# Merge stage of a hybrid trunk layer: sigmoid ahead of the decays on ScalarE, and the last RWKV norm operations moved behind the score rounds on VectorE

## The reference, cut to what the change touches

The program computes one trunk layer on 128 context and 512 latent tokens (640 in all, model width 1024): a norm, an input projection, four token mixers, their gated sum (the merge), an output projection, and a mixture of 64 experts. The merge sums, over the four branches, a sigmoid gate times the projected branch.

## Time and profile before

| | us |
|---|---|
| median of three executions | 1920.91 |
| lowest and highest | 1915.41 and 1922.47 |
| the profiled execution's own time | 1920.86 |
| span of the profiled execution | 1919.2 |
| mean granted TensorE clock | 0.971 of full speed |

### The profile page before, as it was taken

How to read it: one execution, slowest core, us unless ns; L and a number is a source line. 1 busy time by engine, 2 the same in 40 slices (tenths; PEclk the granted TensorE clock), 3 DMA queues, 4 the chain that set the end, 5 groups by cost and what they waited for, 6 DMA issues and landing times. The chain is left out here.

```text
span 1919.2 us, 27223 instructions
## 1 busy us (share of the span) xinstructions
PE 1794.8 (94%) x9540; PEld 973.1 (51%) x9541; DVE 663.4 (35%) x1057; ACT 325.7 (17%) x599; POOL 559.0 (29%) x703
## 2 busy tenths in 40 slices
PE   6998998999979999999987899999999999999956
PEld 4544555998546655555455344444444444444422
DVE  4015603344776333001278222222222222222237
ACT  1002301322533211000120111111111111111101
POOL 0000002232021101111036344444445444444444
PEclk8998998999999999999987999999999999999989
DMA  9731103000111111511400899999889998899367
GB/s 381 287 132 39 55 22 147 4 7 4 43 41 29 54 34 65 197 55 46 159 22 12 312 370 395 402 395 399 334 328 395 403 396 341 326 395 401 139 248 299
DMA packets 109008, 389.17 MB, mean 203 GB/s; under 512 B 16487, under 2 KB 17095, under 8 KB 108410
## 3 DMA queue, kind: packets, MB, share of 16 engines
q1 hardware_dynamic: 77902, 292.29, 40.2%
q0 software_dynamic: 31024, 95.70, 13.1%
HBM read 342.95 MB, written 44.98 MB: 202 GB/s over the span
## 5 line engine op out<-in xcount | busy, mean ns | idle before, releaser
L2192 PE MATMUL ps_gu_b<-slots,proj 128*128 x1120 | 504.9, 594 | 0.0
L2192 PEld LDWEIGHTS ps_gu_b<-slots,proj 128*128 128x128 f32 x1120 | 204.7, 190 | 239.3 <-issue 239.3
L2091 POOL DMA_INDIRECT proj<-h_dram,idx_b x288 | 277.6, 964 | 77.1 <-issue 67.0
L1257 PE MATMUL ps_merge<-hT_back,merge_ring 128*128 128x512 f32 (+1 forms) x1024 | 285.8, 435 | 14.5 <-ACT merge_gate L1348 11.0
L2176 PE MATMUL ps_y_b<-slots,proj 128*128 x560 | 251.8, 592 | 1.1 <-ACT proj L2226 1.1
L1257 PEld LDWEIGHTS ps_merge<-hT_back,merge_ring 128*128 128x128 f32 x1024 | 159.0, 191 | 141.2 <-issue 136.8
L2280 DVE TENSOR_TENSOR proj<-proj,ps_gu_b 128x256 f32<-128x256 f32 x70 | 29.5, 422 | 515.8 <-ACT proj L2217 515.8
L2176 PEld LDWEIGHTS ps_y_b<-slots,proj 128*128 128x128 f32 x560 | 106.3, 190 | 134.8 <-issue 134.8
L2104 POOL DMA_DIRECT2D y_dram<-proj x70 | 41.2, 588 | 323.5 <-ACT proj L2222 323.5
L617 PE MATMUL ps_in<-hT,w_tiles 128*128 128x128 f32 (+1 forms) x384 | 110.4, 449 | 6.2 <-PEq L110 6.2
L1225 POOL TENSOR_TENSOR merged<-merged,merge_part 128x640 f32<-128x640 f32 x23 | 37.7, 1639 | 227.5 <-DVE merge_part L1421 227.5
(11 more groups left out here) (390 smaller groups left out, 1981.2 us busy)
## 6 DMA issues: line engine op xcount, KB each, us to landing
slots<-we_gate SPq DMA_DIRECT2D x64, 1024.0 KB, 10.3
slots<-we_up SPq DMA_DIRECT2D x64, 1024.0 KB, 12.0
slots<-we_down SPq DMA_DIRECT2D x128, 512.0 KB, 5.3
y_dram<-proj POOLq DMA_DIRECT2D x70, 512.0 KB, 6.9
wmod<-w_mod SPq DMA_DIRECT2D x6, 4096.0 KB, 22.5
merge_ring<-w_merge SPq DMA_DIRECT2D x32, 640.0 KB, 3.9
w_tiles<-w_mix SPq DMA_DIRECT2D x22, 512.0 KB, 3.4
proj<-h_dram,idx_b POOLq DMA_INDIRECT x288, 6.2
```

Of the source, the lines that this page charges most:

```text
L1257: mm = pe.matmul(logit(b)[:, lo:hi], w[:, f % 2, k * P:(k + 1) * P], hT[:, k, lo:hi], start=(k == 0), stop=(k == KD - 1))
L2091: pool.indirect_dma_start(xg[:, b, g * D // Q:(g + 1) * D // Q], None, quarters, bass.IndirectOffsetOnAxis(ap=idx[:, b, g:g + 1], axis=0)) ...
L2192: mm = pe.matmul(ps_gu[:, b, :].rearrange("p (c n) -> p c n", c=2), xT[:, b, k, :], w_gu[:, bass.ds(slot, 1), k // 4, :, k % 4, :].rearran ...
```

```diff
--- before.py
+++ after.py
@@ -1390,10 +1390,10 @@
                     decays(n)
                 for j in range(ROUND_AT, 2 * NF):
                     n, f = j - ROUND_AT, j // 2
+                    if j % 2:
+                        sigmoid(f)
                     if 2 <= n and n + BUF < NR:
                         decays(n + BUF)
-                    if j % 2:
-                        sigmoid(f)
                     if j == TURN_AT:
                         turned(kdtok[:].rearrange("p d t n -> p (d t n)"), kd_mm, kd_out)
                         act.activation(sg, pr[:, GG:GG + 2, :], ACT.Sigmoid).then_inc(o_gate, 1)
@@ -1514,9 +1514,6 @@
                 multiply(1)
                 gates(1)
                 products(0)
-                for c in range(2):
-                    ch.link(dve.tensor_scalar(y[:, c, :], y[:, c, :], m.vec[:, LNW + c:LNW + c + 1],
-                                              m.vec[:, LNB + c:LNB + c + 1], ALU.mult, ALU.add))
                 multiply(2)
                 products(1)
                 dve.wait_ge(zeroed, 2)
@@ -1524,8 +1521,6 @@
                     query(n)
                 for n in range(2, 2 + BUF):
                     start(n)
-                ch.link(dve.tensor_add(y, y, pr[:, R_:R_ + 2, :]))
-                dve.tensor_mul(y, y, pr[:, K_:K_ + 2, :]).then_inc(b_ready, 1)
                 for j in range(ROUND_AT, 2 * NF):
                     n, f = j - ROUND_AT, j // 2
                     if n + 2 < NR:
@@ -1536,6 +1531,12 @@
                         multiply(f)
                     if n < NR:
                         copy(n)
+                    if j == TURN_AT:
+                        for c in range(2):
+                            ch.link(dve.tensor_scalar(y[:, c, :], y[:, c, :], m.vec[:, LNW + c:LNW + c + 1],
+                                                      m.vec[:, LNB + c:LNB + c + 1], ALU.mult, ALU.add))
+                        ch.link(dve.tensor_add(y, y, pr[:, R_:R_ + 2, :]))
+                        dve.tensor_mul(y, y, pr[:, K_:K_ + 2, :]).then_inc(b_ready, 1)
                     if SCAN_AT <= j < SCAN_AT + NT - 1:
                         for d in range(2):
                             state(j - SCAN_AT, d)
```

## The result

| | before | after |
|---|---|---|
| median, us | 1918.41 (seven executions) | 1908.01 (seven executions) |
| lowest and highest, us | 1915.41 and 1922.47 | 1903.33 and 1913.12 |
| ratio, 95% interval | | 0.9946 [0.9934, 0.9959] |
| profiled execution: its own time, span, us | 1920.86, 1919.2 | 1907.3, 1905.7 |
| mean granted TensorE clock | 0.971 | 0.973 |

The kernel is faster by 0.54%, or 10.4 us of 1918.4 (7.9 to 12.7 by the interval). The interval lies clear of 1.

What follows compares the result with a forecast made beforehand. TensorE was taken to set the pace where the change acts, standing only for PSUM buffers. Gains of 3.7 + 0.6 + 6.5 = 10.8 us, passed on whole, gave 1910.5 us, between 1905 and 1917.

Steps and rivals of the forecast that it cites:

- The five waits for the sigmoid: TensorE's tile changes in five odd score rounds: with the sigmoid ahead of the decays, all 6.5 us of waiting go.
- The stand of TensorE before score round 1: TensorE's 7.74 us wait: query products start about 4.1 us earlier but fall wholly beside GpSimd's key products; 3.7 us gained.
- The clock: First TensorE round behind the stand, 3.87 us against 2.32 later: a shorter stand may keep 0.6 us of that.
- The scaling by weight and bias: VectorE operations of about 2.5 us, lying in a wait for ScalarE: removing them gives nothing.
- The moved operations: VectorE's norm operations, now after the last copy beside a half tile of 5.6 us and more: no cost.
- The later decays: ScalarE's decays behind the sigmoid: they end some 2 us later and are read a round later.
- The strongest case against: Late decays and GpSimd contention delay query products; score rounds wait about 1.5 us in ten; 1925 us; chance of slower 0.03.

## Why the prediction was nearly right in sum, and off in three of its terms

**The main cause of the gain.** In the halves between which TensorE does the score rounds of the GLA branch, the merge tiles share one pair of PSUM buffers, so TensorE starts the next tile only when ScalarE has taken the sigmoid of the last. With two decay operations (0.74 us each) and a table load (1.28 us) ahead of that sigmoid, TensorE stood at five tile changes. The waits were unequal, because the decays begin when VectorE has done the subtraction they read: 0.52 us after TensorE's score round began at the first (1.86 us of wait), 0.82 us before it began at the last two (0.52 us of wait). With the sigmoid first, its table is loaded while ScalarE waits for the tile, and it is over during the score round. This order alone took all five waits away: 9.2 us off the whole kernel (6.5 to 11.9; ratio 0.9952 [0.9938, 0.9966]; the medians are 7.5 us apart), and 6.49 us in the merge stage, or 7.68 us once the 1.19 us that the slower clock cost in the profiled execution are taken out. It is the larger part of the 10.4 us of the whole change. Moving VectorE's masked copy (of a round's scores out of PSUM) ahead of its multiplication by the gate instead, with the late sigmoid kept, left the time where it was (ratio 0.9997 [0.9981, 1.0012]): it is TensorE's own wait for the buffer that cost.

**The five waits for the sigmoid, forecast to give 6.5 us, gave 7.7 us.** The mechanism was right, that a sigmoid ahead of the decays is over before TensorE needs its buffer; the size was read from the idle times in the rows alone (1.86 + 1.87 + 1.73 + 0.52 + 0.52). In the trace before, the first of the tiles that waited started 4.19 us after the start of the score round ahead of it (554.81 to 559.00), with a round of 2.32 and an idle time of 1.86; in the trace after, without the wait, the tile starts 2.16 us after the round does (550.99 to 553.15), since matmuls overlap by 0.16 us in the records. The stand cost 4.19 - 2.16 = 2.03 us there, and the tile behind it 5.64 instead of 5.57. That is 0.24 us more than the idle time, 1.2 us in five waits: 6.5 + 1.2 = 7.7.

**The stand of TensorE before score round 1, forecast to shrink by 3.7 us, shrank by 2.8 us.** The prediction held that with two norm operations (1.49 and 2.72 us) gone from ahead of them, VectorE's query products would start 4.1 us earlier and lose only 0.4 us of that to GpSimd, which does its key products (the other factor of the same scores) at that time. They started 3.97 us earlier (6.37 us after the last subtractions began before, 2.40 us after), but went from 4.54 to 5.73 us: 3.97 - 1.19 = 2.78 us. The step that failed is the treatment of the multiplication at 2.72 us. Moved behind the score rounds, where GpSimd was idle, the same operation took 1.49 us, so I put 1.23 us of the 2.72 down to contention with GpSimd's key products. Taking the operation away did not take those away; they passed to the next operation in line. The query products took 1.99 us with the key products held back until they were done. So by these times contention cost VectorE 1.23 + (4.54 - 1.99) = 3.78 us before and 5.73 - 1.99 = 3.74 us after, nearly the same. In the run with the key products held back, TensorE's stand was 1.29 us.

By the Trainium skill's page "SBUF — State Buffer", section "Who interferes with whom", a VectorE instruction with two SBUF inputs contends with a GpSimd instruction that reads SBUF, and one with at most one SBUF input outside the 2-port modes does not. The traces agree: the query products (two SBUF inputs) went from 1.99 to 5.73 us beside the key products, while the masked copy, whose data come from PSUM, took 3.12 us beside them and 3.02 without.

**The clock, forecast to give 0.6 us, gave nothing.** The prediction hoped that a shorter stand would spare part of the slow round. After a stand of 4.95 us the round took 4.00 us, against 3.87 after 7.74 us. The granted clock of 534 to 538 us was 0.57 in the changed kernel, largely at the 1.2 GHz level. It stayed at 1.00 only in the run with the key products held back, where the stand was 1.29 us, and the round took 2.40 us.

**No cost and no gain for the rest, as forecast.** The scaling by weight and bias lay in a wait for ScalarE: with and without it TensorE reached the last matmuls ahead of score round 1 at the same point, 23.47 and 23.46 us behind the tile after the second sigmoid. The prediction gave it about 2.5 us; its two instructions took 1.26 us together, which changes nothing in the sum. The moved operations took 4.3 us behind the last score round's copy, and VectorE still waited 6.85 us after them. The later decays were read without a wait. The strongest case against was that late decays and contention with GpSimd hold up the query products, and these the score rounds. The first half of it came in part: some later query products met GpSimd's work, and four of them took 2.72 to 4.46 us instead of 2.0, where in the kernel before one took 3.25 us and the rest at most 2.42. The second half did not: from score round 2 on no round waited.

**The sum.** Forecast 3.7 + 0.6 + 6.5 = 10.8 us; measured in the stage 2.78 - 0.13 + 7.68 = 10.33 us. A term that was 1.2 us too small and two that were 0.9 and 0.7 us too large nearly cancelled, so that the sum came so close is partly luck. From the 1920.9 us of three executions, 10.8 us less is 1910.1 us, where 1910.5 was stated; the 1908.0 measured lies lower mainly because seven executions put the kernel before at 1918.4 us. With the norm move alone the kernel was 2.9 us faster (0.6 to 5.2; ratio 0.9985 [0.9973, 0.9997]). That interval is too wide to tell 2.8 from 3.7 us; the trace of that run does, with a stretch 2.69 us shorter.

## What to carry to other kernels

On an engine (here ScalarE) that serves both a buffer hand-over and a longer side chain, put first what the bottleneck engine waits for, and look whether a table load can then run inside that engine's own wait. When an operation leaves a chain in which two engines contend, value it by its undisturbed time (here twice 1.49 us, against 2.8 us measured): in this case the contention stayed and went to the next operation. And when idle times of a pipelined engine are summed, check one of them against start-to-start times; here each hid another 0.24 us.

One order was not tried. Score round 1 waits only for the masked copy of round 0, while the query products, which stand ahead of that copy on VectorE, are read by round 2. What the copy ahead of them would give is not shown by any run.

## What the runs showed of the hardware beyond what was expected

- VectorE's query products and GpSimd's three key products slowed each other: apart they took 1.99 and 3 x 1.55 = 4.65 us (one key product alone, at 554.64 us of the trace after, took 1.55), 6.64 in all; side by side in the changed kernel both were done from 525.25 to 530.98 us, in 5.73 us. That is 0.9 us less than one after the other.
- The cost of the low clock did not go by the length of the stand. After three stands of 7.74 or 7.75 us the first round took 3.87, 4.61 and 4.01 us, after two of about 4.95 us 4.00 and 3.97 us, and after one of 1.29 us 2.40 us, at a granted clock of 1.00. Where in these the clock falls and rises moved the time of single executions by about 1 us; what sets those points stays open.
